# High and low parts of the weights made by whole chunks of 2048 columns in place of halves

### Which function is being tuned?

```python
def first_block(...):
    mod = jax.nn.silu(c) @ w_ada[l] + b_ada[l]                      # 2048 x 12288
    h = rmsnorm(x, g_pre_attn[l]) * (1.0 + sc_a) + sh_a
    proj = h @ w_in[l]                                              # 2048 x 6144
    ...                                                             # two kinds of attention, 8 heads each
    x = x + gt_a * rmsnorm(mix @ w_out[l], g_post_attn[l])
    h = rmsnorm(x, g_pre_ffn[l]) * (1.0 + sc_f) + sh_f
    f = (jax.nn.silu(h @ w_gate[l]) * (h @ w_up[l])) @ w_down[l]    # D_FF = 5632
    x = x + gt_f * rmsnorm(f, g_post_ffn[l])

def second_block(...):
    mod = jax.nn.silu(c) @ w_ada[l] + b_ada[l]                      # 2048 x 6144
    h = rms_norm(x, norm1_w[l]) * (1.0 + scale) + shift
    proj = h @ w_in[l] + b_in[l]                                    # 2048 x 20496, in 13 parts
    h_a = mlstm_chunkwise(q, k, v, i_pre, f_pre)                    # 8 heads
    ...
    y_a = h_a @ w_proj_a[l]
    y_b = (h_b * jax.nn.silu(z_b)) @ w_proj_b[l]                    # h_b: causal convolution, gated
    merged = jax.nn.sigmoid(g_a) * y_a + jax.nn.sigmoid(g_b) * y_b
    x = x + gate * (merged @ w_out[l])
    return rms_norm(x, normf_w)
```

### What does the change do?

In the sections "ffn", "down" and "second", from their fifth half on, HI and LO are made with one ScalarE and one VectorE instruction for a whole chunk (two neighbouring slots of the ring), issued where the first half's stood; the second half's place is empty. ScalarE waits until both slots are free (`h + 2 - HLS`), where before it waited for one (`h + 1 - HLS`). Both semaphores rise by two at once. TensorE's program is the same. The first section and the first four halves of each later section are as they were, by `it["half"] >= HLS`.

```diff
--- before.py
+++ after.py
@@ -542,6 +542,13 @@
         def by_turns(v):
 
             return v.rearrange("p (a b) -> p b a", a=2)
+
+        def by_chunks(sec, it):
+
+            return sec.name != "first" and it["half"] >= HLS
+
+        def both(v, half):
+            return v[:, half % HLS:half % HLS + 2, :].rearrange("p a b -> p (a b)")
 
         def bank_of(g):
             return 2 * (g % 2)
@@ -661,6 +668,12 @@
 
             def hi_half(sec, i, it, hf):
                 h = sec.half(i, it["half"] + hf)
+                if by_chunks(sec, it):
+                    if hf == 0:
+                        act.wait_ge(landed[it["slot"]], sec.landed(i, it))
+                        act.wait_ge(s.half_used, h + 2 - HLS)
+                        act.activation(both(HI, it["half"]), RAW[:, it["slot"], :], ACT.Copy).then_inc(s.hi_ready, 2)
+                    return
                 if hf == 0:
                     act.wait_ge(landed[it["slot"]], sec.landed(i, it))
                 whole = RAW[:, it["slot"], hf * 1024:(hf + 1) * 1024]
@@ -1617,6 +1630,12 @@
             def split_half(sec, i, it, hf):
                 h = sec.half(i, it["half"] + hf)
                 if is_direct(h):
+                    return
+                if by_chunks(sec, it):
+                    if hf == 0:
+                        dve.wait_ge(s.hi_ready, h + 2)
+                        dve.tensor_tensor(both(LO, it["half"]), RAW[:, it["slot"], :], both(HI, it["half"]).bitcast(F32),
+                                          ALU.subtract).then_inc(s.lo_ready, 2)
                     return
                 dve.wait_ge(s.hi_ready, h + 1)
                 if h and is_direct(h - 1):
```

### What did one profiled run look like?

How to read it: one execution, slowest core, us unless ns; L and a number is a source line. 1 busy time by engine, 2 the same in 40 slices (tenths; PEclk the granted TensorE clock), 3 DMA queues, 4 the chain that set the end, 5 groups by cost and what they waited for, 6 DMA issues and landing times.

```text
span 2263.6 us, 26187 instructions
## 1 busy us (share of the span) xinstructions
PE 2224.8 (98%) x10346; PEld 1899.8 (84%) x10346; DVE 1813.2 (80%) x2423; ACT 1109.1 (49%) x1449; POOL 14.7 (1%) x31
## 2 busy tenths in 40 slices
PE   8999999999999999999999999999999999999998
PEld 5378888788888888888878888888888888888887
DVE  6789999888889888988675677998878796565885
ACT  5355577564434444544464444444445544454453
POOL 0000000000000000000000000000000000000000
PEclk9999999999999999999999999999999999999999
DMA  9989898888889888998746655556666657655563
GB/s 401 420 286 336 313 346 337 322 316 300 296 318 327 294 294 293 324 356 334 268 164 219 211 203 200 195 201 215 216 218 218 214 196 276 212 202 201 196 206 129
DMA packets 87757, 598.48 MB, mean 264 GB/s; under 512 B 10145, under 2 KB 10209, under 8 KB 16593
## 3 DMA queue, kind: packets, MB, share of 16 engines
q1 hardware_dynamic: 85538, 588.95, 72.2%
q0 software_dynamic: 1664, 7.19, 1.0%
q10 hardware_dynamic: 432, 0.66, 0.1%
HBM read 594.62 MB, written 2.13 MB: 264 GB/s over the span
## 4 chain that ended last, share of the span: by engine, by line
PE 79%; DVE 12%; DMA 5%; ACT 3%; issue 2%; DVEq 0%; ACTq 0%
PE PS L1176 19%; PE PS L1201 16%; PE PS L1192 16%; PE PS L1193 16%; PE PS L1181 10%; DVE LO L1625 4%; DMA RAW<-in_w_mod 2%; DVE R L1667 2%; DMA RAW<-in_w_first 2%; DVE RAW L1635 2%; ACT HI L672 1%; DVE X L1716 0%; PE PS L1549 0%; DMA RAW<-in_w_ffn 0%; DVE R L1943 0%
## 5 line engine op out<-in xcount | busy, mean ns | idle before, releaser
L672 ACT ACTIVATE HI<-RAW 128x1024 fp32r<-128x1024 f32 x784 | 824.2, 1055 | 995.2 <-PE PS L1201 597.9
L1625 DVE TENSOR_TENSOR LO<-RAW,HI 128x1024 fp32r<-128x1024 f32 x784 | 956.1, 1224 | 370.1 <-ACT HI L672 365.9
L1192 PE MATMUL PS<-HI,XH 128*128 128x512 f32 x2080 | 798.2, 384 | 4.3 <-ACT HI L672 3.2
L1193 PE MATMUL PS<-HI,XL 128*128 128x512 f32 x2080 | 788.6, 379 | 0.0
L1201 PE MATMUL PS<-LO,XH 128*128 128x512 f32 x2080 | 536.3, 379 | 2.9 <-DVE LO L1625 2.9
L1192 PEld LDWEIGHTS PS<-HI,XH 128*128 128x128 f32 x2080 | 393.4, 189 | 62.9 <-DVE XL L1897 4.4
L1201 PEld LDWEIGHTS PS<-LO,XH 128*128 128x128 f32 x2080 | 393.0, 189 | 60.1 <-DVE LO L1625 4.4
L1193 PEld LDWEIGHTS PS<-HI,XL 128*128 128x128 f32 x2080 | 393.5, 189 | 54.0
L1176 PE MATMUL PS<-HI,XH 128*128 128x512 f32 x1056 | 314.8, 380 | 2.6 <-DVE XL L1739 2.0
L1176 PE MATMUL PS<-HI,XL 128*128 128x512 f32 x1056 | 314.1, 379 | 0.0
L1181 PE MATMUL PS<-LO,XH 128*128 128x512 f32 x1056 | 272.7, 379 | 0.0
(11 more groups left out here) (262 smaller groups left out, 860.3 us busy)
## 6 DMA issues: line engine op xcount, KB each, us to landing
RAW<-in_w_second SPq DMA_DIRECT2D x208, 1024.0 KB, 4.9
RAW<-in_w_mod SPq DMA_DIRECT2D x144, 1024.0 KB, 6.0
RAW<-in_w_ffn SPq DMA_DIRECT2D x88, 1024.0 KB, 5.0
RAW<-in_w_first SPq DMA_DIRECT2D x64, 1024.0 KB, 6.1
RAW<-in_w_down SPq DMA_DIRECT2D x44, 1024.0 KB, 5.1
BIAS<-in_b_in SPq DMA_DIRECT2D x40, 256.0 KB, 5.2
R<-mod_rows POOLq DMA_DIRECT2D x3, 1024.0 KB, 9.6
X<-in_x SPq DMA_DIRECT2D x2, 1024.0 KB, 9.6
```

Of the source, the lines that this page charges most:

```text
L672: act.activation(HI[:, (it["half"] + hf) % HLS, :], whole, ACT.Copy).then_inc(s.hi_ready, 1)
L1192: pe.matmul(PS[:, bank + u, :], XH[:, 2 * n + kk, rows], hi, start=start and kk == 0, stop=False)
L1193: pe.matmul(PS[:, bank + u, :], XL[:, 2 * n + kk, rows], hi, start=False, stop=False)
L1625: dve.tensor_tensor(LO[:, slot, :], RAW[:, it["slot"], hf * 1024:(hf + 1) * 1024], HI[:, slot, :].bitcast(F32), ALU.subtract).then_inc(s.l ...
```

### What were the times without the change?

| | kernel before |
|---|---|
| time, median of 2 runs | 2264.01 us |
| profiled execution, its own time | 2265.4 us |
| its span | 2263.6 us |
| PE (matmul) busy | 2224.8 us, 98% |
| DVE (VectorE) busy | 1813.2 us, 80% |
| ACT (ScalarE) busy | 1109.1 us, 49% |
| mean HBM traffic | 264 GB/s |
| granted TensorE clock, mean | 0.996 |
| HI, ScalarE, 784 halves | 824.2 us busy, 1055 ns each |
| LO, VectorE, 784 halves | 956.1 us busy, 1224 ns each |
| ScalarE idle ahead of HI, waiting for TensorE | 597.9 + 316.8 us |
| VectorE idle ahead of LO, waiting for HI | 365.9 us |

### What was expected?

The prediction took TensorE to set the time where the change acts. Head stalls of 4 to 12 us plus 2 us for the second block's entry and transposes gave about +10 us, 2274 us, range 2265 to 2290.

### Faster or slower?

Run time went up by 1.1%.

The kernel with the change took 2287.43 us (median of 2 runs, 2286.71 to 2288.16), where the kernel before took 2264.01 us: slower by 23 us, a ratio of 1.011 with a 95% interval of 1.0094 to 1.0126. The profiled execution took 2286.71 us, with a span of 2284.9 us.

A forecast was written before the change was run, and what follows sets the result against it.

The forecast's parts named there:

- TensorE sets the time: FFN stretch: TensorE is busy for all 100 us, so making ScalarE or VectorE cheaper there cannot shorten it.
- LO is there 4.4 us after its slots are free: Weight chunks: copy about 2.0 us plus subtraction 2.3 us give LO after 4.4 us, needed after 6.9 us.
- The probabilities of a head come too late for the product with V: mLSTM heads: probabilities end at 1334.1, TensorE's product with V started at 1333.59; a stall of 0.5 to 1.5 us per head.
- the upper bound of 1.5 us: mLSTM heads: top of the predicted stall of 0.5 to 1.5 us in each of 8 heads.
- the 8 us that went into the sum as its middle: mLSTM heads: middle of the 4 to 12 us predicted for stalls in 8 heads.
- the predicted 4 to 12 us: mLSTM heads: total predicted loss from stalls of 0.5 to 1.5 us in each of 8 heads.
- A slack of 2.5 us: FFN and down projection: 2.5 us covers an adaLN chunk of 2.29 us between weight chunks, so most should hold.
- 2 us are added for all else: Entry of the second block and bursts of transposes: 2 us added to the heads' loss.

### Why was the prediction right in its mechanism and wrong in its size?

The prediction said 2274 us, 10 us slower than before, with a range of 2265 to 2290; the kernel took 2287.4 us, 23.4 us slower. The direction held and the time lies within the range, near its upper end; the size forecast was less than half of the measured one.

The main cause: with one copy of 2048 columns on ScalarE and one subtraction of 2048 columns on VectorE, the two engines no longer overlap within a chunk. The subtraction can't begin before the whole copy has ended, so LO comes 1.91 + 2.29 us and a little, 4.3 us, after the ring's slots come free. With four instructions of 1024 columns in the same places and behind the same wait, the second copy runs beside the first subtraction and LO ends after 3.45 us; that kernel took 2272.2 us (ratio to the kernel before 1.0040, interval 1.0025 to 1.0055), the change 2287.4 us (1.0110, 1.0094 to 1.0126). So 15 of the 23 us hang on the size of the instructions: a chunk's LO is complete 0.85 us later, and its first half, which four small instructions deliver after 2.3 us, 2 us later. A kernel with the large copy and small subtractions took 2286.6 us, one with the large subtraction and small copies 2288.3 us: either alone takes the overlap away, and either alone costs all or nearly all of it. (In the first, some 5 of the 24.9 us are falls of TensorE's clock behind waits, told below.) The rest, 8.6 us, is what the wait for two free slots and the second half's place ahead of the work beside the first cost together; alone they cost 7.7 and 3.6 us.

Point by point:

- TensorE sets the time, and cheaper work on VectorE and ScalarE can't shorten it: right. VectorE lost 43 us of work and ScalarE 63 us, and no stretch behind the first section got shorter.
- LO is there 4.4 us after its slots are free, where TensorE needs it after 6.9 us: the first half is right, 4.3 us measured; the second holds where TensorE works through whole halves. The copy took 1.91 us (2.0 predicted), the subtraction 2.29 us (2.3 predicted).
- The probabilities of a head come too late for the product with V, by 0.5 to 1.5 us in each of 8 heads: the chain was right link by link (mask, exponentials, next copy, next subtraction, probabilities), and it was seen; it cost 0.45 us in seven heads and 1.1 us in one, 4.3 us. The chain as worked out gives 0.5 us a head; the upper bound of 1.5 us was drawn from no row, and of the 8 us that went into the sum as its middle this chain cost half.
- The prediction priced the heads by this chain alone. The head has another that crosses the same chunks: the last transposes of q and k on VectorE, then the scores. VectorE was busy there without a gap for 13 us, the transposes stood behind a whole chunk's subtraction, and TensorE waited in four heads, up to 2.1 us, 6.4 us in all. With the transposes moved one half earlier this wait was gone and the kernel took 2282.9 us, 4.5 us less; of the 6.4 us the stage got back 3.6, as some 3 us came back as other waits, most of them for LO. The stage lost 11.4 us, which the predicted 4 to 12 us held by luck: more than half of it came by a path that was not in them.
- A slack of 2.5 us covers the FFN and most of the down projection, and 2 us are added for all else: this is the term that failed. All else cost 9.9 us: 2.1 in the FFN, 2.2 in the down projection and behind it (3.4 of waits less 1.2 that a fall of the clock cost the kernel before), 3.0 up to the transposes of the normed heads, 1.4 at the entry of the last projection, 1.3 at the end. The slack was reckoned for a steady chunk with one adaLN chunk behind it, and there it holds: from 481 to 670 and from 700 to 905 us, in all but the FFN's start and one place, the starts of the same matmuls in the two traces show nothing lost. It was not reckoned for the places where something else already used the lead or where TensorE wants a chunk sooner. In the FFN the loads landed late beside a 1 MB broadcast; ScalarE waited 6.64 us for a load before the change and 6.75 us after it, and before the change the lead of three halves took that up without a loss, whereas now a RAW slot came free 1.8 us later and TensorE lost 1.9 us. At the end of the down projection and of the second block TensorE takes the last four halves first for one half of the rows, then for the other, and needs LO 3.3 us after the slots are free, not 6.9 us; the chunk's LO came after 4.3 us, and 1.3 us were lost at each. With four small instructions nothing was lost at either, and with the large copy alone 0.2 us: there the whole subtraction, which holds back the first half's LO, is what costs. The start of the down projection lost 2.0 us, and nothing with four small instructions. The 3.0 us up to the transposes of the normed heads go mostly with the wait for two free slots: a kernel with that wait alone lost 2.6 us there. At the entry of the last projection that kernel lost 0.8 of the 1.4 us.

The Trainium skill has the rule that the main cause follows. "Perfetto Trace Analysis", section "Optimizing Scalar/DVE Operations", says that larger operations can help an engine that is saturated, and: "If Scalar/Vector aren't saturated, but are causing bubbles on other engines, breaking up instructions may allow work to be completed sooner." The traces agree: at 80% and 49% busy neither engine was saturated, and broken up again the same work took 15 us less.

The costs of the instructions are told by the Trainium skill too. "VectorE: DVE Perf Modes", the section on the TRN2 errata, gives (N + 151)/0.96 ns for a float32 addition of two tensors. That makes 1224 ns for 1024 columns and 2291 ns for 2048; for the subtraction here the profiles show 1224 and 2292 ns.

What stays open: why the wait and the order together cost hardly more than the wait alone (8.6 against 7.7 us, intervals that overlap), and how the 15 us would shrink with a deeper ring, which was not tried.

### What carries over to other kernels?

In a producer chain of two engines that is not what bounds the kernel, the size of the pieces is latency and not throughput: two equal stages on a piece that takes each of them L are done after 2L, on two pieces of half the length after 1.5 L, and making just one of the stages coarse already loses it. Merging saved 0.16 us of VectorE's time a chunk and cost 0.85 us of lead for the chunk and 2 us for its first half. Before trading lead for instructions, don't reckon the slack of the steady state only: list each place where another engine waits at a fixed step (here scores, product with V, group ends, section entries and ends, where the order of the work may change) and each spot where the lead is already spent, as where loads land late, and price them all.

### What did the runs show of the hardware that was not expected?

TensorE's clock fell after some of the waits that a small lead no longer hid. In the kernel with the whole copy it stood for 2.56 us ahead of a head's scores, and the matmuls behind took 0.63 us in place of 0.38 us. Busy time by window in that kernel (length, PE busy, PEld, DVE, ACT, POOL, granted clock, DMA share, GB/s):

```profile
1460.00:1480.00 20.00, 19.17 (x81) 16.30 (x82) 16.60 (x26) 6.42 (x5) 0.00 (x0) 0.91 0.57 203
...
1520.00:1540.00 20.00, 18.17 (x86) 15.62 (x85) 16.90 (x32) 6.23 (x4) 0.00 (x0) 1.00 0.41 147
```

Its timeline at the first of the two falls in the heads:

```profile
1460.63 1.12 PE L1550 MATMUL PS<-R 128*128 128x256 f32 x2 [2.56 <-DVE R L1688]
...
1462.39 0.63 PE L1206 MATMUL PS<-HI,XL 128*128 128x512 f32 x1
...
1464.57 0.38 PE L1206 MATMUL PS<-HI,XL 128*128 128x512 f32 x1
```

The granted clock of 0.91 over 20 us is a stretch at 1.2 GHz among 2.4 GHz. By the starts of the same matmuls in this trace and that of the kernel before, each of the two falls in the heads cost 1.7 us on top of the wait ahead of it. The length of the wait alone does not tell whether a fall follows: the three falls of this kernel followed waits of 2.28, 2.56 and 1.86 us, while none followed its wait of 1.83 us at 1535.87 or, in the kernel with the change, one of 2.11 us. The kernel before had a fall at 1151.5 behind several short waits, the longest of 1.20 us; it cost that execution 1.2 us that the change's did not pay. In the Trainium skill, "TensorE: Matmul & The Clock Gate", section "HAM oscillation — how this bites in real kernels", tells of such falls in kernels whose matmuls wait for loads. Here two of the three waits were for VectorE and one for ScalarE's copy behind a late load, and the trace agrees in what followed, a stretch at the lower level of the clock.
